# Four slots for split weight panels, with the low part in the raw panel's place

**Trace summary.** The page is one execution under the profiler, slowest core; times in us unless marked ns, Lnnn a source line. Parts: engine busy times, 40 slices in busy tenths (PEclk is TensorE's granted clock), DMA queues, the critical chain, the costliest instruction groups (busy, mean ns, idle before and its releaser), DMA issues.

```text
span 2478.8 us, 33735 instructions
## 1 busy us (share of the span) xinstructions
PE 2404.5 (97%) x12328; PEld 2040.3 (82%) x12328; DVE 1529.2 (62%) x1573; ACT 1145.2 (46%) x1189; POOL 39.5 (2%) x41
## 2 busy tenths in 40 slices
PE   6999999999999999999989999999999999999997
PEld 5878887888888888888778788877888888888885
DVE  5565657476666666644556657474766666665455
ACT  3445435354445445444444554353445455454433
POOL 0000001000000000000010000010000000000000
PEclk9999999999999999999989999999999999999998
DMA  7544465555555555555555445655655555555552
GB/s 238 187 155 152 155 222 187 188 202 187 186 186 188 189 190 193 188 189 200 170 166 187 153 141 163 226 188 187 203 186 186 187 190 191 191 186 189 196 193 102
DMA packets 168451, 456.32 MB, mean 184 GB/s; under 512 B 7544, under 2 KB 11928, under 8 KB 149168
## 3 DMA queue, kind: packets, MB, share of 16 engines
q1 hardware_dynamic: 165536, 440.58, 53.0%
q0 software_dynamic: 2832, 14.67, 1.6%
HBM read 453.12 MB, written 2.10 MB: 184 GB/s over the span
## 4 chain that ended last, share of the span: by engine, by line
PE 91%; issue 3%; DVE 3%; ACT 1%; DMA 1%; POOL 0%; SPq 0%; DVEq 0%; ACTq 0%; POOLq 0%
PE ps L1054 49%; PE ps L1026 26%; PE ps L1032 14%; PE ps L1073 1%; ACT w_hi L419 1%; DMA raw<-in_w_in 1%; PE ps L1202 0%; PE ps L1173 0%; DVE xt L681 0%; DVE xt L705 0%; PE ps L1146 0%; DVE xt L709 0%; DVE scratch L780 0%; DVE xt L706 0%; POOL xt L366 0%
## 5 line engine op out<-in xcount | busy, mean ns | idle before, releaser
L657 DVE TENSOR_TENSOR w_lo<-raw,w_hi 128x2048 fp32r<-128x2048 f32 x416 | 953.5, 2292 | 880.7 <-ACT w_hi L419 878.9
L419 ACT CAST w_hi<-raw 128x2048 fp32r<-128x2048 f32 x416 | 795.2, 1912 | 1241.0 <-PE ps L1054 752.2
L1054 PE MATMUL ps<-w_hi,xT 128*128 128x512 f32 (+1 forms) x3840 | 1172.5, 387 | 0.0
L1054 PEld LDWEIGHTS ps<-w_hi,xT 128*128 128x128 f32 x3840 | 721.4, 189 | 143.8
L1054 PE MATMUL ps<-w_lo,xT 128*128 128x512 f32 (+1 forms) x1920 | 751.3, 391 | 9.7 <-DVE xT L663 8.5
L1026 PE MATMUL ps<-xT,w_hi 128*128 128x512 f32 x2816 | 673.8, 391 | 4.0 <-ACT w_hi L419 4.0
L1026 PEld LDWEIGHTS ps<-xT,w_hi 128*128 128x128 f32 x2816 | 518.5, 189 | 105.2 <-ACT w_hi L419 4.8
L1054 PEld LDWEIGHTS ps<-w_lo,xT 128*128 128x128 f32 x1920 | 363.5, 189 | 88.1 <-issue 11.2
L1032 PEld LDWEIGHTS ps<-xT,w_lo 128*128 128x128 f32 x2816 | 361.0, 191 | 13.7
L1032 PE MATMUL ps<-xT,w_lo 128*128 128x256 f32 x2816 | 365.3, 283 | 0.0
L946 DVE SCALAR_TENSOR_TENSOR work<-scratch,small,work 128x254 f32 (+3 forms) x176 | 76.9, 479 | 6.0 <-DVE work L946 0.2
(11 more groups left out here) (127 smaller groups left out, 778.6 us busy)
## 6 DMA issues: line engine op xcount, KB each, us to landing
raw<-in_w_ffn_up SPq DMA_DIRECT2D x176, 1024.0 KB, 5.1
raw<-in_w_ffn_down SPq DMA_DIRECT2D x88, 1024.0 KB, 4.8
raw<-in_w_in SPq DMA_DIRECT2D x84, 1024.0 KB, 5.0
raw<-in_w_out SPq DMA_DIRECT2D x32, 1024.0 KB, 5.5
raw<-in_w_ple_gate SPq DMA_DIRECT2D x32, 1024.0 KB, 4.9
vec<-in_ln_g POOLq DMA_DIRECT2D x4, 1024.0 KB, 6.8
vec<-in_ln_b POOLq DMA_DIRECT2D x4, 1024.0 KB, 6.0
raw<-in_w_ple_proj SPq DMA_DIRECT2D x4, 1024.0 KB, 4.8
```

The lines of the kernel that those rows point to most:

```text
L419: nc.scalar.copy(w_hi[:, at % SPLIT_SLOTS, :], raw[:, at % RAW_SLOTS, :]).then_inc(hi_split, 1)
L657: tt(w_lo[:, at % SPLIT_SLOTS, :], raw[:, at % RAW_SLOTS, :], w_hi[:, at % SPLIT_SLOTS, :].bitcast(F32), ALU.subtract).then_inc(panels_spl ...
L1054: done = mm(bank, x, w, start=first and n == 0, stop=last and n == 2)
```

**Old kernel.**

| what | value |
|---|---|
| time, median of 3 runs | 2476.83 us (2476.77 to 2479.84) |
| profiled execution: time, span | 2480.49 us, 2478.8 us |
| TensorE (PE) busy | 2404.5 us, 97% |
| VectorE (DVE) busy | 1529.2 us, 62% |
| ScalarE (ACT) busy | 1145.2 us, 46% |
| mean granted TensorE clock | 0.989 of full speed |
| moved by DMA | 456.32 MB, 184 GB/s |
| one cast to the high part (L419), 416 of them | 1912 ns |
| one subtraction to the low part (L657), 416 of them | 2292 ns |
| one 1 MB load of an up panel, issue to landing | 5.1 us (median) |
| SyncE's waits for subtractions before it loads | 2109.0 us in 411 waits |

**Reference program.**

```python
for i in range(DEPTH):                                  # 2 layers
    proj = x @ w_in[i]                                  # 2048 x 5376, split into rq, rk, rv, rg, aq, ak, av
    ret = silu(rg) * head_group_norm(retention_chunkwise(rotary(rq), rotary(rk), rv))
    att = sliding_window_attention_sinks(rotary(aq), rotary(ak), av, sinks)
    x = layer_norm(ALPHA * x + concat(ret, att) @ w_out[i])             # 2048 x 2048
    gate, up = split(causal_depthwise_conv(x @ w_ffn_up[i]))            # 2048 x 11264
    ffn = (silu(gate) * up) @ w_ffn_down[i]                             # 5632 x 2048
    ple = (p[i] @ w_ple_proj[i]) * sigmoid(x @ w_ple_gate[i] + b_ple_gate[i])
    x = layer_norm(ALPHA * x + ffn + ple)
```

**Patch.** A load now waits until TensorE has used the panel four before it, and the raw panel and the low part share one place: VectorE's subtraction overwrites the raw panel with the low part. High and low parts have four slots each, in the same amount of memory. ScalarE's cast waits only for the load to have landed.

```diff
-RAW_SLOTS, SPLIT_SLOTS = 4, 2
+SLOTS = 4
...
-        raw = sb("raw", [P, RAW_SLOTS, PANEL])
-        w_hi = sb("w_hi", [P, SPLIT_SLOTS, PANEL], F32R)
-        w_lo = sb("w_lo", [P, SPLIT_SLOTS, PANEL], F32R)
+        w_hi = sb("w_hi", [P, SLOTS, PANEL], F32R)
+        w_lo_at = nc.sbuf_base
+        w_lo = sb("w_lo", [P, SLOTS, PANEL], F32R)
+        raw = nc.alloc_sbuf_tensor_at("raw", [P, SLOTS, PANEL], F32, offset=w_lo_at)
...
             def load(l, at, i, step, src, shape):
-                s = at % RAW_SLOTS
+                s = at % SLOTS
-                sp.wait_ge(panels_split, layered(l, PANELS, at + 1) + i * step)
+                sp.wait_ge(panels_used, layered(l, PANELS, at + 1) + i * step)
...
             def split(l, at, i=0, step=0):                       # ScalarE
-                act.wait_ge(raw_arrived[at % RAW_SLOTS],
-                            (layered(l, PANELS // RAW_SLOTS, at // RAW_SLOTS + 1) + i * (step // RAW_SLOTS)) * 16)
-                act.wait_ge(panels_used, layered(l, PANELS, at + 1) + i * step)
-                nc.scalar.copy(w_hi[:, at % SPLIT_SLOTS, :], raw[:, at % RAW_SLOTS, :]).then_inc(hi_split, 1)
+                act.wait_ge(raw_arrived[at % SLOTS],
+                            (layered(l, PANELS // SLOTS, at // SLOTS + 1) + i * (step // SLOTS)) * 16)
+                nc.scalar.copy(w_hi[:, at % SLOTS, :], raw[:, at % SLOTS, :]).then_inc(hi_split, 1)
...
             def split(l, at, i=0, step=0):                       # VectorE
                 dve.wait_ge(hi_split, layered(l, PANELS, at + 1) + i * step)
-                tt(w_lo[:, at % SPLIT_SLOTS, :], raw[:, at % RAW_SLOTS, :],
-                   w_hi[:, at % SPLIT_SLOTS, :].bitcast(F32), ALU.subtract).then_inc(panels_split, 1)
+                tt(w_lo[:, at % SLOTS, :], raw[:, at % SLOTS, :],
+                   w_hi[:, at % SLOTS, :].bitcast(F32), ALU.subtract).then_inc(panels_split, 1)
...
-            dve.sem_inc(panels_split, RAW_SLOTS)
...
-            pe.sem_inc(panels_used, SPLIT_SLOTS)
+            pe.sem_inc(panels_used, SLOTS)
```

More of the change, by code:

```diff
@@ L207, in build @@
         ps = ctx.enter_context(nc.psum_tensor("ps", [P, 8, BANK], F32))
-        raw_arrived = [sem(f"raw_arrived{s}") for s in range(RAW_SLOTS)]
+        raw_arrived = [sem(f"raw_arrived{s}") for s in range(SLOTS)]
         hi_split = sem("hi_split")
@@ L413, in split @@
             def split(l, at, i=0, step=0):
-                act.wait_ge(raw_arrived[at % RAW_SLOTS],
-                            (layered(l, PANELS // RAW_SLOTS, at // RAW_SLOTS + 1) + i * (step // RAW_SLOTS)) * 16)
-                act.wait_ge(panels_used, layered(l, PANELS, at + 1) + i * step)
-                nc.scalar.copy(w_hi[:, at % SPLIT_SLOTS, :], raw[:, at % RAW_SLOTS, :]).then_inc(hi_split, 1)
+                act.wait_ge(raw_arrived[at % SLOTS],
+                            (layered(l, PANELS // SLOTS, at // SLOTS + 1) + i * (step // SLOTS)) * 16)
+                nc.scalar.copy(w_hi[:, at % SLOTS, :], raw[:, at % SLOTS, :]).then_inc(hi_split, 1)
             def used(l, n):
-                return layered(l, PANELS, n + SPLIT_SLOTS)
+                return layered(l, PANELS, n + SLOTS)
             def take_transposed(l, norm):
@@ L1016, in columns_by_tokens @@
             def columns_by_tokens(l, at, i, first_bank, first_chunk, first, last):
-                s = at % SPLIT_SLOTS
+                s = at % SLOTS
                 def weights(k, c):
@@ L1038, in columns_by_tokens @@
                     high(k)
-                pe.wait_ge(panels_split, layered(l, PANELS, at + 1 + RAW_SLOTS) + i * UP_BODY)
+                pe.wait_ge(panels_split, layered(l, PANELS, at + 1) + i * UP_BODY)
                 for k in range(4):
@@ L1046, in panel @@
             def panel(l, at, i, step, products, show=False):
-                pe.wait_ge(panels_split, layered(l, PANELS, at + 1 + RAW_SLOTS) + i * step)
+                pe.wait_ge(panels_split, layered(l, PANELS, at + 1) + i * step)
                 for at_product, (bank, hi, lo, x_hi, x_lo, first, last, wait) in enumerate(products):
@@ L1095, in wide @@
                 panel(l, at, i, step,
-                      tokens_by_columns(at % SPLIT_SLOTS, 1, D_MODEL, [slot], lambda m, n: ps[:, 4 * m + n, :],
+                      tokens_by_columns(at % SLOTS, 1, D_MODEL, [slot], lambda m, n: ps[:, 4 * m + n, :],
                                         first, last, xh, xl, order, waits), show)
-            pe.sem_inc(panels_used, SPLIT_SLOTS)
+            pe.sem_inc(panels_used, SLOTS)
             pe.wait_ge(ident_loaded, 16)
@@ L1109, in project_kv @@
                     panel(l, KV_AT + n, 0, 0,
-                          tokens_by_columns((KV_AT + n) % SPLIT_SLOTS, 8, 256, range(8 * n, 8 * n + 8),
+                          tokens_by_columns((KV_AT + n) % SLOTS, 8, 256, range(8 * n, 8 * n + 8),
                                             lambda m, n: ps[:, m, :], n == 0, n == 1))
@@ L1235, in _ @@
                         panel(l, at, 0, 0,
-                              tokens_by_columns(at % SPLIT_SLOTS, 4, 512, range(4 * j, 4 * j + 4),
+                              tokens_by_columns(at % SLOTS, 4, 512, range(4 * j, 4 * j + 4),
                                                 lambda m, n: ps[:, 2 - 2 * (q % 2) + m, :], j == 0, j == 3))
@@ L1252, in _ @@
                         panel(l, at, 0, 0,
-                              tokens_by_columns(at % SPLIT_SLOTS, 2, 1024, (8 + 2 * j, 9 + 2 * j),
+                              tokens_by_columns(at % SLOTS, 2, 1024, (8 + 2 * j, 9 + 2 * j),
                                                 lambda m, n: ps[:, 4 * m + 2 * right + n, :], j == 0, False,
```

**After the run.** The kernel now needs 0.69% less time.

| | before | after |
|---|---|---|
| median | 2479.78 us (6 runs, 2476.77 to 2480.22) | 2461.86 us (6 runs, 2460.61 to 2462.74) |
| ratio, 95% interval | | 0.9931 [0.9918, 0.9943] |
| profiled execution: time, span | 2480.49, 2478.8 us | 2460.61, 2458.9 us |

What follows compares the result with a forecast made beforehand. The prediction took TensorE to bound the kernel, busy for 97% of the span. From 2476.8 us it took 4.0 (up-projection), 6.0 (attention) and about 1 (clock), giving 2466; it forecast 2466.5 us, range 2460 to 2475.

Steps and rivals of the forecast that it cites:

- The main cause: The change acts only where a split held by its slot sits in an in-order queue ahead of work TensorE needs.
- The streams: Long streams of up and down panels: TensorE waits for nothing there, so the deeper split changes no time.
- The start of the up-projection: TensorE stands still 2.0 us per layer, gate sums queued behind a held subtraction on VectorE; 4.0 us go.
- The clock: Granted clock of 0.83 over 10 us at the 500 us stop, about 1.7 us per layer; about 1 counted.
- Attention: TensorE waits 6.0 us for normalised probabilities, which VectorE queues behind a held subtraction; those 6.0 us go.
- The load has room: Landing, cast and subtraction take 9.3 us against three panels, 16.3 us; fits with 7 us to spare, nothing added.
- the feared case: Fewer buffered panels at sublayer boundaries: some eight come 2 us late each, gains eaten, 2482 us; slower: chance 0.08.
- The 1.9 us on the embedding panel: TensorE's wait on the embedding panel stays at 1.9 us, since a norm pass orders that split.

**Why the prediction was right, and where its size was off.**

**The main cause.** The gain comes from casts and subtractions that no longer stand, waiting for a free slot, in the in-order queues of ScalarE and VectorE ahead of work that TensorE needs. With every cast put back to wait for the panel two before it, and the new slots and loads kept, the kernel took 2479.19 us, a ratio of 1.0002 to the kernel before: the whole gain was gone. With the slots, loads and waits of before, and only the order on VectorE changed so that the first gate sums and the normalisation of the probabilities run ahead of the subtraction that held them, it took 2465.25 us, 13.2 us less than before. The Trainium skill (PSUM — Partial Sum Buffer, "Engine vs sequencer instructions") says that the queues of ScalarE, VectorE and GpSimd are strictly first in, first out. The trace agrees: where the cast of the first up panel alone was made to wait again, VectorE idled 9.00 us in front of that panel's subtraction, and the gate sums behind it started only after it.

**The streams gain nothing.** The prediction said that TensorE already ran without a wait through the long streams of up and down panels, so that a deeper split would change nothing there. Right: over the first layer's up and down panels the lead of the changed kernel, that is, by how much the same matmul starts earlier than before, went from 12.0 to 12.2 us.

**The start of the up-projection.** The prediction took the 4.0 us that TensorE stood still there for a wait for the gate sums behind a held subtraction, although the profile named a cast. Right, and confirmed alone: making the cast of the first up panel of each layer wait again, 2 casts of 416, cost 6.2 us (2468.02 against 2461.86) and brought a wait of 4.0 us back, this time under the name of the sums. In the traces the change won 2.2 and 2.1 us at the two stops, and 1.6 us more behind the first.

**The clock.** The prediction read a fall of the granted clock behind this stop in the first layer, put it on both layers as 3.4 us, and counted about 1 us of that. The 1.6 us are that item: the fall (0.83 over 10 us) is gone after the change. It came in the first layer only; behind the same stop of the second layer the trace before has a clock of 1.00 and nothing to give back. In part this item is luck of the profiled execution: with every cast held again the same two stops of 2.0 us brought no fall.

**Attention: the term that was mis-sized.** The prediction put 6.0 us on the probabilities, from the waits of TensorE's matmuls. They were worth 7.9: the lead grows by 4.0 and 3.9 us up to the last of the transposes in the two layers. The row of matmul waits counts 0.54, 1.08, 0.67 and 0.71 us per layer; the weight loads of the same transposes, whose starts are recorded, idle 0.96, 1.50, 0.29, 1.09, 0.41 and 1.14 us. Before the change this row of weight-load waits read:

```profile
PEld ps L1073 <- DVE scratch L780: 8.8, 10, 1.5
```

to which two waits of 0.96 us come that the profile files under "issue": 10.7 in all. That is 2.8 us too high, where the matmuls' row is 1.9 too low; the shift of the same matmul between two traces gives the true size. The Trainium skill (Perfetto Trace Analysis, "Summary: the profiler window per engine type") says that the end of a TensorE instruction in a profile is an estimate. The trace agrees in effect: the matmuls' idle time, taken from such ends, came out a quarter under the time that was won (6.0 against 7.9 us). That the estimate is the reason was not tested. A second term was left out: the first output panels after attention waited 0.7 us, both layers together, for the split of the attention's own result, another step behind a held split, and 0.6 us per layer were won there. With only the casts in the attention steps made to wait again the kernel took 2471.62 us, 9.8 more, and both rows of waits were back.

**The load has room.** The prediction counted 9.3 us from a free slot to a finished low part against three panels, 16.3 us, and so added nothing. Right: the median landing of an up panel was 5.0 us (5.1 before), the first up panel's subtraction ended 6.6 us before TensorE began that panel (485.40 against 491.99), and the fewer buffered panels at the norms brought no wait of their own, where the feared case had 16 us: the one new wait, 0.61 us at the second gate panel, stands with 0.65 us in the reordered kernel too, which has the old loads. The 1.9 us on the embedding panel, which the prediction let stand, stayed as well (two waits of 0.92 us).

**The start of the program: a term that was left out.** The change takes one of the two waits in front of a cast away, and at the program's first cast that is worth up to 1.28 us. ScalarE loads an activation table there. With two waits the table load stood behind the one for the first panel's landing; with one it runs while the panel lands. Before, then after:

```profile
17.68 1.28 ACT L419 ACT_TABLE_LOAD   x1 [2.92 <-DMA raw<-in_w_in]
18.97 1.90 ACT L419 CAST w_hi<-raw 128x2048 fp32r<-128x2048 f32 x1
...
14.81 1.28 ACT L418 ACT_TABLE_LOAD   x1
16.23 1.90 ACT L418 CAST w_hi<-raw 128x2048 fp32r<-128x2048 f32 x1
```

The traces of the other kernels go the same way: with every cast held and with the order changed the table load waits for the landing (16.32 and 16.68 us), with only the up panels or only attention held it does not (15.09 and 14.83). In all six the first key/value matmul starts 6.75 us behind this cast. No run changed this place alone; but all casts held cost 17.3 us, the up panels and attention alone 6.2 and 9.8, and the 1.4 us between are of its size.

**The sum.** Forecast 2466.5 us, a gain of 10.3 on the 2476.83 that the first three runs gave; measured 2461.86, a gain of 16.6 on the 2478.43 us that 19 runs of the kernel before gave. Attention (9.1 in place of 6.0), the two stops (4.3 in place of 4.0), the clock behind them (1.6 in place of 1) and the start of the program (1.3 in place of nothing) make 16.3. The two traces differ by more, 19.9 us at the last matmul, and the rest of that is chance. At the start the panel landed some 1.5 us earlier, and the three kernels with the same code up to there began their first key/value matmul at 22.98, 23.14 and 24.17 us. Another 1.0 us came there with a higher clock (0.79 over 24 to 32 us against 0.57), which the kernel with every cast held also had. And 0.9 came with a higher clock at the second layer's key/value panel, told in the last section.

**What to carry to other kernels.**

When a saturated engine still stops now and then, look at what stands ahead of the instruction that it waits for, in that instruction's own queue: an operation that waits for a slot delays all behind it. Either more slots or another order takes the delay away; here the order alone, without a byte of memory, gave 13.2 us and the slots 16.6. The slots free every queue at once, and an order only the places that were reordered: the 0.7 us at the first output panel stayed with the order and went with the slots. TensorE's wait rows give the size of such a stop only roughly: here the matmuls' row gave 6.0 and the weight loads' 10.7 us for 7.9 that were won.

**What the runs showed of the hardware that was not expected.**

- Stops of the same length did not always bring the clock down. At the start of the up-projection TensorE stood still for 2.0 us in both layers of the kernel before, of the changed kernel with the cast of the first up panel made to wait again, and of the same with every cast made to wait again. Of these six stops two were followed by a granted clock of 0.83 over 10 us, a mix of 2.4 and 1.2 GHz (500 to 510 us before, 495 to 505 with the panel held), and four by 1.00. A fall cost about 1.6 us.
- After the norm between the layers the clock stood at 1.2 GHz in all the traces. Before, the first key/value matmuls ran at 0.50 from 1255 to 1260 us; after the change the same stretch (1243 to 1248) had 0.69, and the lead grew there by 0.9 us, with no change in the work. It does not follow the slots: the first 24 matmuls of that panel took 5.3 us before and 4.4 after, but also 4.3 us with the old slots and another order on VectorE, and 5.3 and 5.2 us with the new slots and the casts, all or those of attention, made to wait again.
